# A hybrid decoder block: expert rows added to h in DRAM by the scatter, instead of stored as four rows per token and summed at the end

**Profile.** The page is one execution under the profiler, slowest core; times in us unless marked ns, Lnnn a source line. Parts: engine busy times, 40 slices in busy tenths (PEclk is TensorE's granted clock), DMA queues, the critical chain, the costliest instruction groups (busy, mean ns, idle before and its releaser), DMA issues.

```text
span 2148.6 us, 24227 instructions
## 1 busy us (share of the span) xinstructions
PE 2034.6 (95%) x8333; PEld 1465.1 (68%) x8333; DVE 1177.3 (55%) x1233; ACT 893.5 (42%) x890; POOL 385.0 (18%) x385
## 2 busy tenths in 40 slices
PE   7799999999999959999999999999999999999991
PEld 5587787888788547667667667667667667667660
DVE  7255556454301247656656656646646646646634
ACT  5343422333422125545445445445445445445421
POOL 4333354333244011010010010010010010010000
PEclk9899999999999968999999999999999999999996
DMA  5122232222432526898889888888899889888845
GB/s 149 49 79 79 69 81 69 70 75 76 134 98 67 228 104 255 317 323 333 323 324 333 326 321 334 325 320 334 323 318 337 323 318 335 324 316 333 324 148 209
DMA packets 189158, 494.33 MB, mean 230 GB/s; under 512 B 16920, under 2 KB 115296, under 8 KB 155744
## 3 DMA queue, kind: packets, MB, share of 16 engines
q1 hardware_dynamic: 179072, 474.89, 62.7%
q0 software_dynamic: 9360, 16.80, 2.1%
q10 hardware_dynamic: 688, 2.13, 0.2%
HBM read 490.10 MB, written 20.97 MB: 238 GB/s over the span
## 4 chain that ended last, share of the span: by engine, by line
PE 89%; DVE 5%; issue 2%; ACT 1%; DMA 1%; POOL 0%; DVEq 0%; POOLq 0%; ACTq 0%; SPq 0%
PE ps L951 20%; PE ps L938 11%; PE ps L935 11%; PE ps L936 11%; PE ps L678 8%; PE ps L680 8%; PE ps L679 8%; PE ps L858 3%; PE ps L929 1%; PE ps L960 1%; DVE gt L1635 1%; PE ps L810 1%; PE ps L922 1%; PE ps L725 1%; PE ps L736 1%
## 5 line engine op out<-in xcount | busy, mean ns | idle before, releaser
L1629 DVE TENSOR_TENSOR gul<-guw,guh 128x2048 fp32r<-128x2048 f32 x256 | 583.4, 2290 | 418.0 <-ACT guh L1209 418.0
L1209 ACT CAST guh<-guw 128x2048 fp32r<-128x2048 f32 x256 | 488.6, 1910 | 243.4 <-PE ps L938 243.4
L951 PE MATMUL ps<-dnw,actT 128*128 128x512 f32 x1024 | 444.7, 592 | 0.0
L935 PE MATMUL ps<-guh,xTh 128*128 128x512 f32 x1024 | 410.3, 401 | 0.0
L936 PE MATMUL ps<-gul,xTh 128*128 128x512 f32 x1024 | 403.4, 394 | 0.0
L951 PEld LDWEIGHTS ps<-dnw,actT 128*128 128x128 f32 x1024 | 194.6, 190 | 234.2 <-issue 229.6
L532 POOL TENSOR_TENSOR split<-wraw,split 128x1024 fp32r<-128x1024 f32 (+1 forms) x100 | 242.0, 2426 | 416.5 <-ACT split L1014 415.9
L938 PE MATMUL ps<-guh,xTl 128*128 128x512 f32 x1024 | 279.2, 394 | 0.0
L678 PE MATMUL ps<-xh,split 128*128 128x512 f32 x672 | 269.6, 401 | 0.6 <-DVE attT L1459 0.6
L680 PE MATMUL ps<-xh,split 128*128 128x512 f32 x672 | 264.9, 394 | 0.0
L679 PE MATMUL ps<-xl,split 128*128 128x512 f32 x672 | 264.8, 394 | 0.0
(11 more groups left out here) (281 smaller groups left out, 1844.3 us busy)
## 6 DMA issues: line engine op xcount, KB each, us to landing
guw<-in_w_gate_up SPq DMA_DIRECT2D x256, 1024.0 KB, 6.7
dnw<-in_w_down SPq DMA_DIRECT2D x128, 1024.0 KB, 4.9
wraw<-in_w_in SPq DMA_DIRECT2D x84, 512.0 KB, 3.8
guw<-y_rows SPq DMA_DIRECT2D x4, 2048.0 KB, 15.7
hres<-in_x SPq DMA_DIRECT2D x8, 512.0 KB, 6.1
wraw<-in_w_mlstm_out SPq DMA_DIRECT2D x8, 512.0 KB, 3.7
wmix<-in_w_mix_out SPq DMA_DIRECT2D x8, 512.0 KB, 6.8
wraw<-in_w_attn_out SPq DMA_DIRECT2D x8, 256.0 KB, 2.8
```

The lines of the kernel that those rows point to most:

```text
L935: mm(ps[:, GUB + n, :], xTh[:, k, :], guh[k % 4][:, cols], start=False, stop=False)
L951: last = mm(ps[:, DNB + n, :], actT[:, k, :], dnw[:, k, n * BANK:(n + 1) * BANK], start=False, stop=(k == KD - 1))
L1209: nc.scalar.copy(guh[k % 4][:], guw[:, k, :]).then_inc(gu_rounded, 1)
L1629: tt(gul[:, k, :], guw[:, k, :], guh[k % 4][:], ALU.subtract).then_inc(gu_split, 1)
```

**Starting point.**

| | before |
|---|---|
| time, median of three runs | 2150.99 us (2149.54 to 2151.02) |
| profiled execution: its span | 2148.6 us |
| TensorE busy | 2034.6 us (95%) |
| VectorE busy | 1177.3 us (55%) |
| ScalarE busy | 893.5 us (42%) |
| GpSimd busy | 385.0 us (18%) |
| software DMA queue (gathers, scatters) | 9360 packets, 16.80 MB, 2.1% of 16 engines |
| hardware DMA queue of SyncE | 474.89 MB, 62.7% of 16 engines |
| reload of `y_rows` | 4 transfers of 2048 KB, median 15.7 us from issue to landing |

**Computes.**

```python
def reference(x, positions, g_mix, w_in, ..., g_final):
    h = x
    xn = rms_norm(h, g_mix[l])
    ...                                       # attention and mLSTM mixers, merged
    h = h + merged @ w_mix_out[l]
    h = h + moe_ffn(rms_norm(h, g_ffn[l]), w_router[l], b_router[l], w_gate_up[l],
                    b_gate_up[l], w_down[l], b_down[l])
    return rms_norm(h, g_final)

def moe_ffn(xn, ...):                         # 512 tokens, D = 1024, 32 experts, top 4, float32
    logits = (xf @ w_router + b_router)
    top_logits, top_idx = lax.top_k(logits, TOP_K)
    gates = jax.nn.softmax(top_logits, axis=-1)
    ...
    def expert_block(args):
        xb, e = args
        hg = xb @ w_gate_up[e] + b_gate_up[e]
        gate = jnp.minimum(hg[:, 0::2], SWIGLU_LIMIT)
        up = jnp.clip(hg[:, 1::2], -SWIGLU_LIMIT, SWIGLU_LIMIT)
        act = (up + 1.0) * (gate * jax.nn.sigmoid(SWIGLU_ALPHA * gate))
        return act @ w_down[e] + b_down[e]
    ys = lax.map(expert_block, (xs, block_e)).reshape(n_rows, D) * row_w[:, None]
    return jnp.zeros((T, D)).at[row_tok].add(ys)
```

**Modification.** The residual h is stored to a DRAM tensor `h_rows` after the mixers, by ScalarE's queue, and the scatter of each expert adds its rows to it there (`compute_op=ALU.add`). `h_rows` has 128 rows more than there are tokens; the slot p of an expert that has no token goes to row T + p, so that all 128 rows are written in each turn. These spare rows are filled once from the zeroed `xg`. As each token's index is now its row in both tensors, the table per expert has three entries instead of four, VectorE's work on the order within the top four goes, and the two indices of a slot come from one value by two operations instead of one. The last stage reloads 512 x 1024 of `h_rows` into `hres`; no sum is left in it. `g_final` is loaded earlier, into a tile of its own.

```diff
@@ -113,9 +113,9 @@
     xn_rows = nc.dram_tensor("xn_rows", (T, D), F32).ap()
-    y_rows = nc.dram_tensor("y_rows", (T * TOP_K, D), F32).ap()
+    h_rows = nc.dram_tensor("h_rows", (T + P, D), F32).ap()
     xn_v = xn_rows.rearrange("(i p) d -> p i d", p=P)
-    y_v = y_rows.rearrange("(i p k) d -> p i (k d)", p=P, k=TOP_K)
+    h_v = h_rows.rearrange("(i p) d -> p i d", p=P)
...
@@ -252,8 +251,9 @@
     yw = ex.tensor("yw", [P, D])
-    tbl = ex.tensor("tbl", [P, E + 2, NT, 4])
-    te = ex.tensor("te", [P, NT, 4])
+    tbl = ex.tensor("tbl", [P, E + 2, NT, 3])
+    te = ex.tensor("te", [P, NT, 3])
+    spare = ex.tensor("spare", [P, 1])
     sels = ex.tensor("sels", [P, NT, P])
...
@@ -362,8 +362,7 @@
-        yfin = guw[:].rearrange("p (i a) n -> p i (a n)", i=NT)
-        gfin = dnw[:, 0, :]
+        gfin = gffn[:]
...
@@ -482,11 +481,11 @@
+            sp.wait_ge(hw_ready, NT)
+            nc.sync.dma_start(gfin, g_final.rearrange("(a d) -> a d", a=1).to_broadcast([P, D])).then_inc(gfin_in, DMA)
             sp.wait_ge(all_stored, 1)
-            sp.wait_ge(dn_used, KD // 2 * E)
-            nc.sync.dma_start(gfin[:], g_final.rearrange("(a d) -> a d", a=1).to_broadcast([P, D])).then_inc(gfin_in, DMA)
             for i in range(NT):
-                nc.sync.dma_start(yfin[:, i, :], y_v[:, i, :]).then_inc(y_in[i], DMA)
+                nc.sync.dma_start(hres[:, i, :], h_v[:, i, :]).then_inc(hfin_in[i], DMA)
             for i in range(NT):
...
@@ -570,10 +569,7 @@
             own.step(g.iota(iota_e[:], pattern=[[1, E]], base=0, channel_multiplier=0, allow_small_or_imprecise_dtypes=True))
-            own.step(g.iota(iota_k[:], pattern=[[1, TOP_K]], base=0, channel_multiplier=0, allow_small_or_imprecise_dtypes=True))
-            own.step(g.iota(tokf[:, 0, :], pattern=[[P, NT]], base=-ABSENT, channel_multiplier=1,
-                            allow_small_or_imprecise_dtypes=True))
-            own.step(g.iota(tokf[:, 1, :], pattern=[[TOP_K * P, NT]], base=-ABSENT, channel_multiplier=TOP_K,
+            own.step(g.iota(tokf[:], pattern=[[P, NT]], base=-ABSENT, channel_multiplier=1,
                             allow_small_or_imprecise_dtypes=True))
...
@@ -583,10 +579,12 @@
             own.step(g.memset(pool_tick[:], 0.0))
-            own.step(g.memset(tbl[:, E:E + 2, :, 1:4], 0.0))
+            own.step(g.iota(spare[:], pattern=[[0, 1]], base=T, channel_multiplier=1, allow_small_or_imprecise_dtypes=True))
+            own.step(g.memset(tbl[:, E:E + 2, :, 1:3], 0.0))
             g.memset(xg[:], 0.0).then_inc(late_ex, 1)
             pool.wait_ge(late_ex, 1)
-            pool.wait_ge(tbl_ready, 4)
+            g.dma_start(h_v[:, NT, :], xg[:]).then_inc(dump_stored, DMA)
+            pool.wait_ge(tbl_ready, 3)
             for i in range(NT):
...
@@ -596,7 +594,7 @@
             def gather(e, m, xi):
-                pool.wait_ge(meta_ready, 2 * (m + 1))
+                pool.wait_ge(meta_ready, 3 * (m + 1))
                 pool.wait_ge(gathered, DMA * xi)
...
@@ -610,11 +608,12 @@
                 g.tensor_tensor(pool_tick[:], pool_tick[:], pool_tick[:], ALU.mult)
-                g.indirect_dma_start(out=y_rows, out_offset=bass.IndirectOffsetOnAxis(ap=sidx[:, 0:1], axis=0),
-                                     in_=yw[:], in_offset=None,
-                                     bounds_check=T * TOP_K - 1, oob_is_err=False).then_inc(y_stored, DMA)
+                g.indirect_dma_start(out=h_rows, out_offset=bass.IndirectOffsetOnAxis(ap=sidx[:, 0:1], axis=0),
+                                     in_=yw[:], in_offset=None, compute_op=ALU.add,
+                                     bounds_check=T + P - 1, oob_is_err=True).then_inc(y_stored, DMA)
             table_of(0, 0)
+            pool.wait_ge(dump_stored, DMA)
             gather(0, 0, 0)
...
@@ -625,6 +624,7 @@
+            pool.wait_ge(h_stored, NT * DMA)
             expert_turn(1)
...
@@ -909,7 +909,7 @@
                 for i in range(NT):
-                    last = mm(ps[:, TB1, 0:4], sels[:, i, :], te[:, i, :], start=(i == 0), stop=(i == NT - 1))
+                    last = mm(ps[:, TB1, 0:2], sels[:, i, :], te[:, i, 1:3], start=(i == 0), stop=(i == NT - 1))
                 last.then_inc(meta_mm, 1)
...
@@ -917,7 +917,7 @@
                     if b == 1:
-                        pe.wait_ge(meta_ready, 2 * (m + 1))
+                        pe.wait_ge(meta_ready, 3 * (m + 1))
                     for k in range(4):
...
@@ -966,7 +966,7 @@
             gate_up(0, 0, 0)
-            pe.wait_ge(meta_ready, 4)
+            pe.wait_ge(meta_ready, 6)
             slots_of(2)
...
@@ -1195,6 +1195,7 @@
                 std(1, i, h_ready, 2 * (i + 1), yw[:], h_square, h_std)
+                nc.scalar.dma_start(h_v[:, i, :], hres[:, i, :]).then_inc(h_stored, DMA)
                 sc.wait_ge(hw_ready, i + 1)
...
@@ -1275,8 +1276,9 @@
+            a(warm[:], eps[:], ACT.Sqrt).then_inc(act_step, 1)
             for i in range(NT):
-                std(2, i, f_sum, i + 1, ps[:, 0:2, :].rearrange("p b n -> p (b n)"), f_square, f_std)
+                std(2, i, hfin_in[i], DMA, ps[:, 0:2, :].rearrange("p b n -> p (b n)"), f_square, f_std)
...
@@ -1582,8 +1584,6 @@
             v.tensor_copy(memb[:], member).then_inc(memb_ready, 1)
-            own.step(tt(oht, oh, iota_k[:].unsqueeze(1).unsqueeze(3).to_broadcast(full), ALU.mult))
-            own.step(v.tensor_reduce(kth, over_k(oht), AX.X, ALU.add))
             dve.wait_ge(gk_ready, 1)
...
@@ -1591,11 +1591,8 @@
             entry = lambda n: tbl[:, 0:E, :, n].rearrange("p e i -> p i e")
-            per_tok = lambda n: tokf[:, n, :].unsqueeze(2).to_broadcast([P, NT, E])
-            v.tensor_copy(entry(3), gte).then_inc(tbl_ready, 1)
-            tt(entry(1), member, per_tok(0), ALU.mult).then_inc(tbl_ready, 1)
-            own.step(tt(oht[:, :, 0, :], member, per_tok(1), ALU.mult))
-            tt(entry(2), oht[:, :, 0, :], kth, ALU.add).then_inc(tbl_ready, 1)
+            v.tensor_copy(entry(2), gte).then_inc(tbl_ready, 1)
+            tt(entry(1), member, tokf[:].unsqueeze(2).to_broadcast([P, NT, E]), ALU.mult).then_inc(tbl_ready, 1)
             dve.wait_ge(pos_mm, 1)
...
@@ -1613,8 +1610,9 @@
                 dve.wait_ge(meta_mm, m + 1)
-                ts(idx_of[:, bass.ds(e, 1), :].rearrange("p a c -> p (a c)"), ps[:, 6, 1:3], float(ABSENT), None, ALU.add).then_inc(meta_ready, 1)
-                v.tensor_copy(gate_of[:, bass.ds(e, 1)], ps[:, 6, 3:4]).then_inc(meta_ready, 1)
+                ts(idx_of[:, bass.ds(e, 1), 0], ps[:, 6, 0:1], float(ABSENT), None, ALU.add).then_inc(meta_ready, 1)
+                ts(idx_of[:, bass.ds(e, 1), 1], ps[:, 6, 0:1], float(ABSENT), spare[:, 0:1], ALU.add, ALU.min).then_inc(meta_ready, 1)
+                v.tensor_copy(gate_of[:, bass.ds(e, 1)], ps[:, 6, 1:2]).then_inc(meta_ready, 1)
...
@@ -1708,15 +1706,7 @@
             for i in range(NT):
-                dve.wait_ge(y_in[i], DMA)
-                y = yfin[:, i, :]
-                own.mark(tt(y[:, 0:D], y[:, 0:D], y[:, D:2 * D], ALU.add))
-                own.step(tt(y[:, 2 * D:3 * D], y[:, 2 * D:3 * D], y[:, 3 * D:4 * D], ALU.add))
-                own.step(tt(y[:, 0:D], y[:, 0:D], y[:, 2 * D:3 * D], ALU.add))
-                tt(hres[:, i, :], hres[:, i, :], y[:, 0:D], ALU.add).then_inc(f_sum, 1)
-                if i:
-                    scaled_out(i - 1)
-            scaled_out(NT - 1)
+                scaled_out(i)
```

More of the change, by code:

```diff
@@ L146, in hybrid_block @@
     iota_e = router.tensor("iota_e", [P, E])
-    iota_k = router.tensor("iota_k", [P, TOP_K])
-    tokf = router.tensor("tokf", [P, 2, NT])
+    tokf = router.tensor("tokf", [P, NT])
     tri = router.tensor("tri", [P, P], BF16)
@@ L274, in hybrid_block @@
     pos1 = up[:, NT * E:2 * NT * E].rearrange("p (i e) -> p i e", i=NT)
-    kth = up[:, 2 * NT * E:3 * NT * E].rearrange("p (i e) -> p i e", i=NT)
     gte = up[:, 3 * NT * E:4 * NT * E].rearrange("p (i e) -> p i e", i=NT)
@@ L333, in hybrid_block @@
                              "up_read", "gt_ready", "sg_ready2", "act_ready", "act_T", "actT_ready", "gcur_ready", "y_ready", "y_stored"))
-        all_stored, gfin_in, f_sum, f_square, f_std, o_ready, o_stored = (
-            sem(n) for n in ("all_stored", "gfin_in", "f_sum", "f_square", "f_std", "o_ready", "o_stored"))
+        all_stored, gfin_in, f_square, f_std, o_ready, o_stored = (
+            sem(n) for n in ("all_stored", "gfin_in", "f_square", "f_std", "o_ready", "o_stored"))
+        h_stored, dump_stored = sem("h_stored"), sem("dump_stored")
         pool_over, dve_over, act_over = sem("pool_over"), sem("dve_over"), sem("act_over")
-        y_in = [sem(f"y_in{i}") for i in range(NT)]
+        hfin_in = [sem(f"hfin_in{i}") for i in range(NT)]
         xn_stored = [sem(f"xn_stored{i}") for i in range(NT)]
```

**After the run.** Run time went down by 0.9%.

| | before | after |
|---|---|---|
| time, median | 2150.81 us (2149.54 to 2151.02, 4 runs) | 2131.24 us (2128.92 to 2132.16, 4 runs) |
| ratio | | 0.991, 95% interval 0.9896 to 0.9924 |
| profiled execution: its span | 2148.6 us | 2127.1 us |

A forecast was written before the change was run, and what follows sets the result against it. It took TensorE to bound the expert turns, where the extra operation and the lost router work cancel; 2151 - 23.8 (tail) + 3 (last scatter) gave about 2130. It predicted 2130.5 us, range 2124 to 2140.

The forecast's parts named there:

- The tail saves 23.8 us: Behind the last scatter: reloading 2 MB instead of 8, without four-row sums, takes 10.5 us instead of 34.3, 23.8 saved.
- The heavier last scatter gives 3 us back: Last scatter: with all 128 rows, read and written back, estimated at 6.2 us instead of 3.18, 3 us lost.
- One more VectorE operation per turn costs 2.5 us, and the router's lost work gives 2.3 back: Before each turn's row transposes 0.08 us more, 2.5 in all; router loses a reduction and three smaller operations, 2.3; these cancel.
- In the turns the scatter costs nothing while it fits in the idle share of the DMA engines: Expert turns: TensorE-bound, DMA engines 89% busy; heavier scatter is free below the 11% left, some 4 us of 38.
- The strongest way to a slower kernel: Expert turns: adding scatter takes over 10 us of DMA engines, TensorE waits about 5 us a turn, about 2290 us; slower 0.13.

**Why the prediction was right, and where its terms were off.**

The main cause of the gain of 19.6 us is the tail behind the last scatter. Before, 8 MB of expert rows were reloaded and VectorE made four additions per tile of 128 tokens; now 2 MB of h are reloaded and nothing is added. From the first reload to the last scaling this stretch took 34.3 us and takes 10.7, 23.6 us less. It is shown to be both things at once: with three of the four additions taken out of the old kernel and all 8 MB still loaded the whole took 2144.04 us, 6.0 less; with a quarter of the bytes and all the additions it took 2147.2 us, 2.9 less. Loads of 4.9 us and VectorE work of 6.2 us per tile overlapped, so either alone uncovers the other. Two small steps of the diff that the forecast did not name help. `g_final` is loaded earlier, so its 512 KB no longer stand ahead of the reload; from the old kernel with a quarter of the bytes, whose first tile landed after 5.86 us and not 3.37, I estimate that at 2 to 2.5 of the 23.6 us, and no run tried it alone. And ScalarE's table load for the root, 1.28 us, now runs beside the last scatter.

**The tail saves 23.8 us.** Right: 23.6 in the profiled execution. The forecast had the last tile land 7.5 us after the first issue, with 3 us of work behind it, and so it was: it landed after 7.5 us, 0.15 us before ScalarE's square of that tile began, and 3.0 us passed from there to the end. But the engines' own chain, four squares and four scalings (1.28 us each, starting 1.4 us apart) behind a first tile that landed after 3.4 us, is just as long, so loads and engines were level. In four variants of the changed kernel with the same tail the third tile came 0.65 to 0.88 us too late and the stretch took 11.1 to 11.4 us; the saving is 22.9 to 23.6 us, and to have hit it within 0.2 is partly luck. The forecast also read the old tail as 22.2 us of load and additions in the rest. In fact 22.2 us is the last tile's time from its own issue, 1.6 us behind the first, and from the first landing at 9.1 us on VectorE worked almost without a pause, with only the last square and root behind it, 25.2 us in all; the 34.3 us are the same either way. The Trainium skill, in "DMA: Bandwidth & Descriptors", section "Anatomy of one DMA", gives a fit of 2.0 us plus the bytes at 436 GB/s for a DMA issued by GpSimd; for one of 2 MB that would be an estimate of 6.8 us. Here SyncE issued four of 512 KB, and the last had landed 7.5 us after the first issue.

**The heavier last scatter gives 3 us back.** Right: 6.39 us instead of 3.18. Of the two reasons named, more rows and reading back, only the second counts. With the addition taken out and all 128 rows written the scatter took 3.40 us, and with the addition kept and the absent rows skipped 6.15: adding costs 3.0 us, the spare rows 0.2. That an accumulating DMA reads its destination and writes it later is what the Trainium skill states ("DMA: Bandwidth & Descriptors", section "Rules for kernel authors"); the 3.0 us fit it, and no row here shows the read by itself. The same section asks for unique indices in one DMA; the kernel gives each absent slot a spare row of its own, and no run here tried the same row twice.

**One more VectorE operation per turn costs 2.5 us, and the router's lost work gives 2.3 back.** The router part lost 2.45 us. The operation was mis-sized: it was priced like its neighbour, 0.08 us, and it puts TensorE's transposes back by 0.13 us. It also takes the minimum with a value per partition and lasts 0.21 us where its neighbours last 0.15, and the operation behind it starts 0.12 us later, where behind its neighbours the next one starts after 0.06 to 0.07. That is 4.0 us over 30 turns. With both indices made by one operation again, turns went from 40.35 back to 40.22 us and the kernel took 2126.35 us, 4.6 less than with two. The stage of the turns still grew by only 2.7 us, because its start was 1.4 us shorter: TensorE's granted clock was at half (1.2 GHz) through the router and its waits, and rose to full (2.4 GHz), with the engine just then busy without a pause, 20.9 us after the first selection of slots instead of 22.9. A second stretch at half clock, beside a pause of TensorE (busy for 0.8 us of the five from 830 us on; before, for 1.5 us of the five from 835 on), lasted 3.4 us instead of 6.8. This is luck at least in part. The old kernel with a quarter of the reload, whose code up to the tail is unchanged, had its clock back after 20.0 us, and a start 0.5 us shorter; in four variants of the changed kernel the start was 0.6 to 1.3 us shorter than before. Why was not tried.

**In the turns the scatter costs nothing while it fits in the idle share of the DMA engines.** That it costs nothing is right. The share of the engines went from 0.89 to 0.91 and no wait for a load appeared; with the adding scatter in place and one index operation, each of 30 turns took 40.22 us, as before the change. Issuing each adding scatter twice brought the share to 0.96, and the turns stayed at 40.35 us to the hundredth; the whole took 2134.29 us, and in the profiled execution the tail, where the second scatter stands behind the first, was 3.5 us longer. The idle share as the measure of the room left is not shown, and the traces point to another: what is used up is the time by which a load lands before it is read. Three of an expert's eight gate and up loads are issued only 11 us before ScalarE reads them. The tightest landed at least 3.1 us ahead before the change, 2.9 after, and 0.46 with the scatter doubled. The strongest way to a slower kernel, 5 us a turn and 2290 us, needed over 10 us of all engines for a scatter; the changed kernel's software queue, gathers included, takes 9.9% of the engines in the turns, 4.0 us of 40.35.

**What was put at nothing without a word: the store of h.** It goes out on ScalarE's queue ahead of the normalised rows that the gathers read, and their last store landed 12.0 us after its issue instead of 8.5. ScalarE waited 1.5 us for it off the path, and it was there 4 us before GpSimd went on; the router part got shorter by its full 2.45 us, so no cost shows.

The forecast was 2130.5 us and the time 2131.24. Its errors, 0.1 us of router, 1.5 us of VectorE operation and 0.2 to 0.9 us in the tail, are partly covered by the faster start of the turns.

**What to carry to other kernels.**

A tail in which loads and vector work overlap is worth little to either remedy alone: find the change that removes both, and price it by the longer of the two that remain. An addition made by the scatter was cheap here where the scatter is off the path, even with the DMA engines 90% busy, and cost its full extra latency once, at the end. Before leaning on idle DMA time, look at how long before its reader the tightest load lands, not at the mean share. In a loop of 32 turns look first at tiny operations in front of a wait of the busy engine: here one 128 x 1 operation too many costs more than the adding scatter itself.

**What the runs showed of the hardware.**

- A scatter of 128 rows of 4 KB landed in 3.6 us (median of the turns) as a plain write and in 6.1 to 6.2 us with an addition; its instruction on GpSimd lasted 1.04 us against 1.60.
- Skipping the absent rows cut the software queue's bytes in the same turns from 7.32 to 5.01 MB and its share of the engines from 9.9% to 6.2%, but neither the packets (2736 against 2723) nor, by more than 0.24 us, the landing.
- Small VectorE operations on 128 x 1 in PSUM lasted 0.15 us but started 0.06 to 0.07 us apart; the one with an operand per partition lasted 0.21 us, and its successor started 0.12 us behind it.
- The shares of the two DMA queues do not simply add: for the same 121 MB of weight loads the hardware queue's share was 85.5% before, 80.9% beside the adding scatter and 79.7% beside two.
- A DMA share of 0.96 with 347 GB/s did not delay a consumer whose loads are issued 11 to 29 us ahead; the tightest landed 0.46 us before its reader.
